# Splitting the RMS norm at two layer entries and reordering the spatial unit's work in a two-block transformer kernel

### What does this kernel compute?

```python
def rmsnorm(x, g):
    xf = x.astype(jnp.float32)
    y = xf * lax.rsqrt(jnp.mean(xf * xf, axis=-1, keepdims=True) + EPS)
    return y.astype(x.dtype) * g

def modulate(h, shift, scale):
    return h * (1 + scale) + shift

def gmlp_gate(u, v, ln_g, ln_b, w_s, b_s):
    B, n, _ = u.shape
    vn = layernorm(v, ln_g, ln_b).reshape(B, n // GM_CHUNK, GM_CHUNK, GM_GROUPS, GM_GW)
    mixed = jnp.einsum('gpq,bnqgc->bnpgc', w_s, vn) + jnp.swapaxes(b_s, 0, 1)[:, :, None]
    return u * mixed.reshape(B, n, BRANCH_W)
```

### What was edited?

- The RMS norm of both layer entries is split into context (256 tokens) and stream (512 tokens). Squares and sums of both, and for the context the whole norm with scale and shift, are moved ahead of the block change: into the end of the first block for the first layer, behind the last expert's work for the second. Behind the change stay, for the stream, root, reciprocal, product, scale and shift.
- In the first block's end VectorE takes 5 of the 8 final affine tiles of ScalarE. At the end of the first layer the context's expert sums come ahead of the stream's.
- The scale vectors (`layer_scalars`) are made ahead of the block change too.
- Spatial unit: the statistics of v come ahead of the additions of u's first pair, its root between u's two pairs, and in the last layer all four mixes stand together, each in its own bank of PSUM.
- The weight sums of v (`slab_sums` on GpSimd) stay where they were, behind the block change.

The diff, cut to its core:

```diff
+    def layer_scalars(step, l):
+        V = nc.vector
+        for sg, m, g in ((SG1, 1, "g_norm1"), (SG2, 4, "g_norm2")):
+            step(V.scalar_tensor_tensor(...))
+    def rms_mean(pe, bank, sq, cn, k, ready, made):
+        wt(pe, ready, k + 1)
+        mm = pe.matmul(PS[:, bank, 0:cn], ones_d, at(sq, cn), start=(k == 0), stop=(k == KT - 1))
+        if k == KT - 1:
+            inc(mm, made)
+    def ctx_root(act, bank):
+        wt(act, "ln_csum", 1)
+        inc(nc.scalar.activation(at(RMS_C, CTX), PS[:, bank, 0:CTX], ACT.Sqrt, bias=sb(EPS + 2, 1)), "ln_csd")
+    def ctx_inverse(dve, step):
+        wt(dve, "ln_csd", 1)
+        step(nc.vector.reciprocal(at(RMS_C, CTX), at(RMS_C, CTX)))
+    def ctx_norm(k):
+        inc(nc.vector.tensor_tensor(at(HB + k * T2, CTX), at(X2 + k * T2, CTX), at(RMS_C, CTX), ALU.mult), "ln_cnorm")
+    def ctx_modulated(act, l, k):
+        wt(act, "ln_cnorm", k + 1)
+        y = at(HB + k * T2, CTX)
+        nc.scalar.activation(y, y, ACT.Identity, bias=at(MODS[l] + 2 * k + 1, 1), scale=at(SG1 + 2 * k + 1, 1))
...
@@ layer entry, TensorE
-            ln_pe(pe, xk, T2, [(S("mod_ready"), base.get("mod_ready", 0) + 1)], center=False)
@@ spatial unit, TensorE
-                if g >= 2:
+                if g >= 2 and not last:
                     wt(pe, "gm_done", g - 1)
-                    b = 4 + g % 2 * 2 + n // 4
+                    b = 4 + g if last else 4 + g % 2 * 2 + n // 4
             def first_mixes():
-                mix(0)
-                mix(1)
+                for g in range(4 if last else 2):
+                    mix(g)
...
@@ end of the first layer, TensorE
-                turn_sums(range(CTX // P, T2 // P))
                 turn_sums(range(CTX // P))
+                scatter_c(N_EXP // 4 - 1)
+                turn_sums(range(CTX // P, T2 // P), lambda i: rms_mean(pe, 0, hb(i), CTX, i, "ln_csq", "ln_csum"))
-                scatter_x(N_EXP // 2 - 1)
-                scatter_c(N_EXP // 4 - 1)
+                scatter_x(N_EXP // 2 - 1, lambda i: square_sum(i - 2))
+                for k in range(KT - 2, KT):
+                    square_sum(k)
@@ layer entry, ScalarE
-            ln_act(act, xk, hb, T2, EPS + 2, lambda k: modulated(SG1, 0, k, both), center=False, ...)
+            wt(act, "ln_xsum", 0)
+            nc.scalar.activation(at(RMS_X, SEQ), PS[:, X_BANK, :], ACT.Sqrt, bias=sb(EPS + 2, 1)).then_inc(S("ln_sd"), 1)
+            for k in range(KT):
+                act.wait_ge(S("ln_norm"), n_norm * KT + k + 1)
+                modulated(SG1, 0, k, both[1:]).then_inc(S("ln_out"), 1)
@@ end of the first layer, ScalarE
+                for k in range(KT):
+                    wt(act, "moe_res", KT + k + 1)
+                    inc(nc.scalar.activation(at(hb(k), CTX), at(xk(k), CTX), ACT.Square), "ln_csq")
+                ctx_root(act, 0)
+                for k in range(KT):
+                    wt(act, "moe_res", 3 * KT + k + 1)
+                    inc(nc.scalar.activation(at(hb(k) + CTX, SEQ), at(xk(k) + CTX, SEQ), ACT.Square), "ln_xsq")
+                    ctx_modulated(act, l + 1, k)
@@ layer entry, VectorE (the scale vectors taken out, then)
-            ln_dve(dve, step, xk, hb, T2, center=False)
+            step(V.reciprocal(at(RMS_X, SEQ), at(RMS_X, SEQ)))
+            for k in range(KT):
+                V.tensor_tensor(at(hb(k) + CTX, SEQ), at(xk(k) + CTX, SEQ), at(RMS_X, SEQ), ALU.mult).then_inc(S("ln_norm"), 1)
@@ spatial unit, VectorE
-            seven_adds(dve, u7[0], proj_parts, plain(YC, 0, q0, hn))
             for n in range(nt):
                 wt(dve, "v_made", len(v7))
                 step(V.bn_stats(stats[:, 6 * n:6 * n + 6], at(VR + n * BW, BW)))
...
-            seven_adds(dve, u7[1], proj_parts, plain(YC, 1, q0, hn))
+            seven_adds(dve, u7[0], proj_parts, plain(YC, 0, q0, hn))
             wt(dve, "gm_sd", 1)
             step(V.reciprocal(mv[:, :, 1], mv[:, :, 1]))
...
+            seven_adds(dve, u7[1], proj_parts, plain(YC, 1, q0, hn))
@@ end of the first block, TensorE
-        ln_pe(pe, hk, T1, [(S("res2"), KT), (S("ctx_taken"), KT - 2)], total=total_of(2))
+        for k in range(5):
+            ctx_mean(k)
+        ln_pe(pe, hk, T1, [(S("res2"), KT), (S("ctx_taken"), KT - 2)], total=total_of(2),
+              between=lambda: [ctx_mean(k) for k in range(5, KT)])
+        for k in range(KT):
+            rms_mean(pe, X_BANK, HB + k * T2 + CTX, SEQ, k, "ln_xsq", "ln_xsum")
@@ end of the first block, ScalarE
+        for k in range(KT):
+            ctx_modulated(act, 0, k)
+        for k in range(KT):
+            act.wait_ge(S("ln_norm"), n_ln * KT + k + 1)
+            inc(nc.scalar.activation(at(HB + k * T2 + CTX, SEQ), at(hk(k) + N_META, SEQ), ACT.Square,
+                                     bias=pc("ln2_b", k), scale=pc("ln2_g", k)), "ln_xsq")
+        for k in range(N_AFF, KT):
+            nc.scalar.activation(at(X2 + k * T2 + CTX, SEQ), at(hk(k) + N_META, SEQ), ACT.Identity,
+                                 bias=pc("ln2_b", k), scale=pc("ln2_g", k))
@@ end of the first block, VectorE
+        ctx_inverse(dve, step)
+        for k in range(KT):
+            ctx_norm(k)
...
+        for k in range(N_AFF):
+            dve.wait_ge(S("ln_norm"), n_ln * KT + k + 1)
+            V.tensor_scalar(at(X2 + k * T2 + CTX, SEQ), at(hk(k) + N_META, SEQ), pc("ln2_g", k), pc("ln2_b", k),
+                            ALU.mult, ALU.add)
```

More of the change, by code:

```diff
@@ L633, in stat, with ln_pe @@
         return PS[:, b:b + 2, 0:t // 2]
-    def ln_pe(pe, x, t, pre, center=True, total=None):
+    def ln_pe(pe, x, t, pre, center=True, total=None, between=None):
         n = ln_n["pe"]
@@ L652, in ln_pe @@
             pe.nop().then_inc(S("ln_sum"), 1)
+        if between:
+            between()
         for k in range(KT):
@@ L716, in build @@
     LNB2 = [SCR + 4096, SCR + 4096 + 2 * T2]
+    RMS_C = SCR + 4096 + 2 * T2
+    RMS_X = RMS_C + CTX
+    X_BANK = 4
     dve_steps = [0]
@@ L729, in spread, with value_sums @@
         return ap.rearrange("p (c n) -> p c n", c=n)
+    def layer_scalars(step, l):
+        V = nc.vector
+        for sg, m, g in ((SG1, 1, "g_norm1"), (SG2, 4, "g_norm2")):
+            step(V.scalar_tensor_tensor(
+                out=at(sg, KT * 2).rearrange("p (k v) -> p k v", v=2),
+                in0=at(MODS[l] + m * KT * 2, KT * 2).rearrange("p (k v) -> p k v", v=2), scalar=1.0,
+                in1=at(col[f"{g}{l}"], KT).unsqueeze(2).to_broadcast([P, KT, 2]), op0=ALU.add, op1=ALU.mult))
+        lam_init = 0.8 - 0.6 * float(np.exp(-0.3 * l))
+        step(V.tensor_scalar(at(SUBC, 1), pc(f"subln{l}"), 1.0 - lam_init, ROOT_SCALE, ALU.mult, ALU.mult))
+        step.done()
+    def rms_mean(pe, bank, sq, cn, k, ready, made):
[9 more added lines that the diff above has]
+        step(nc.vector.reciprocal(at(RMS_C, CTX), at(RMS_C, CTX)))
+        step.done()
+    def ctx_norm(k):
[4 more added lines that the diff above has]
+        nc.scalar.activation(y, y, ACT.Identity, bias=at(MODS[l] + 2 * k + 1, 1), scale=at(SG1 + 2 * k + 1, 1))
+    def value_sums(l):
+        return lambda p: [at(KR + i * 8 * P, 8 * P).rearrange("p (k n) -> p k n", n=2 * P) for i in range(3)]
     def attention_units(l):
@@ L752, in first_slabs @@
         for n, c in (("v", 7), ("u", 6)):
-            stream(sp, f"{n}{l}", cols(view(I["w_in_2"][l]), c * BW))
+            stream(sp, f"{n}{l}", cols(view(I["w_in_2"][l]), c * BW),
+                   pre=[(S("ln_csum"), 1)] if l == 0 and n == "u" else ())
     def layer(l):
@@ L875, in layer @@
         assert ATT_SCALE == 2.0 ** -3
-        n_norm = [ln_n["pe"]]
+        n_norm, n_out = 3 + l, 2 + l
         HT = HB + KT * T2
@@ L1015, in _ @@
                 seven_products(pe, p, of_slab(KR), h7, early_q, 2 * P, near_set, tokens=n,
-                               first=None if n else ln_tile(n_norm[0]))
+                               first=None if n else ln_tile(n_out))
             wt(pe, "small_in", 16 * n_small)
@@ L1040, in first_mixes @@
             def first_mixes():
-                mix(0)
-                mix(1)
+                for g in range(4 if last else 2):
+                    mix(g)
             for n, p in enumerate(qa7):
                 seven_products(pe, p, of_pair(EARLY_S), h7, early_q, hn, near_set, between=first_mixes if n else None)
-            mix(2)
-            mix(3)
+            if not last:
+                mix(2)
+                mix(3)
             for n, p in enumerate(va7):
@@ L1323, in scatter_c, with turn_sums @@
                 scatter(YEC[0], PTGC, "spread_c", 0, CTX)
-            def turn_sums(tiles):
+            def turn_sums(tiles, beside=None):
                 nonlocal n_res
@@ L1333, in turn_sums @@
                     inc(tr, "scattered")
+                    if beside:
+                        beside(i)
                 n_res += KT
@@ L1447, in _, with square_sum @@
             else:
-                scatter_x(N_EXP // 2 - 1)
```

(102 more changed lines are left out.)

### What did one profiled run look like?

One profiled execution on the slowest core, in us unless ns is written; L12 is line 12 of the kernel. 1 busy time (PEld: TensorE's weight loads), 2 busy tenths in 40 slices (PEclk: granted clock), 3 DMA queues, 4 the chain that ended last, 5 costly groups with the idle time before them and its releaser, 6 DMA issues. The chain is left out here.

```text
span 4296.2 us, 65511 instructions
## 1 busy us (share of the span) xinstructions
PE 4016.1 (93%) x28448; PEld 2715.9 (63%) x28448; DVE 1671.8 (39%) x2580; ACT 1049.4 (24%) x2188; POOL 816.0 (19%) x640
## 2 busy tenths in 40 slices
PE   8999999999999799898999799999789999979888
PEld 6788889887888567566555443333576678833332
DVE  2685754364444332627434300000436364421102
ACT  2213422222110221616211311211215152221111
POOL 2100023123450021112233101110121234400000
PEclk9999999999999899999999899999999999989999
DMA  3684300122233112010112399998221102379997
GB/s 110 213 287 129 92 14 4 63 79 93 79 92 95 52 43 86 6 59 1 59 59 98 147 375 391 386 387 326 100 75 37 59 21 88 128 309 427 427 427 308
DMA packets 194193, 668.88 MB, mean 156 GB/s; under 512 B 11750, under 2 KB 75942, under 8 KB 169334
## 3 DMA queue, kind: packets, MB, share of 16 engines
q1 hardware_dynamic: 188022, 644.01, 39.8%
q0 software_dynamic: 5888, 20.70, 1.6%
HBM read 642.52 MB, written 22.15 MB: 155 GB/s over the span
## 5 line engine op out<-in xcount | busy, mean ns | idle before, releaser
L521 PE MATMUL psum<-arena 128*128 128x264 f32 (+2 forms) x7280 | 1833.6, 414 | 50.0 <-ACT arena L1456 18.8
L521 PEld LDWEIGHTS psum<-arena 128*128 128x128 f32 x7280 | 1383.8, 191 | 495.5 <-issue 45.9
L1345 PE MATMUL psum<-arena 128*64 128x512 f32 x3072 | 697.4, 601 | 44.0 <-DMA arena<-in_w_e 39.7
L1345 PEld LDWEIGHTS psum<-arena 128*64 128x64 f32 x3072 | 211.6, 137 | 467.1 <-issue 425.4
L553 ACT ACTIVATE arena<-psum 128x256 f32<-128x256 f32 (+2 forms) x405 | 169.7, 419 | 925.3 <-PE psum L521 891.2
L452 POOL TENSOR_TENSOR arena<-arena 128x512 f32<-128x512 f32 (+1 forms) x114 | 162.3, 1423 | 1041.3 <-PE psum L521 1041.3
L2298 DVE TENSOR_TENSOR arena<-arena,psum 128x512 f32<-128x512 f32 x32 | 22.0, 688 | 789.0 <-PE psum L1353 534.1
L382 PE MATMUL psum<-arena 128*128 128x265 f32 (+2 forms) x1120 | 256.1, 386 | 3.3 <-ACT arena L2971 3.3
L382 PEld LDWEIGHTS psum<-arena 128*128 128x128 f32 (+1 forms) x1120 | 208.7, 188 | 43.0 <-ACT arena L2971 3.7
L2733 PE MATMUL psum<-arena 64*64 64x64 f32 x7424 | 225.7, 219 | 8.6 <-issue 4.5
L2733 PEld LDWEIGHTS psum<-arena 64*64 64x64 f32 x7424 | 223.9, 135 | 11.6 <-issue 8.8
(11 more groups left out here) (395 smaller groups left out, 3908.6 us busy)
## 6 DMA issues: line engine op xcount, KB each, us to landing
arena<-in_w_e SPq DMA_DIRECT2D x192, 2048.0 KB, 12.9
arena<-in_w_in SPq DMA_DIRECT2D x38, 2048.0 KB, 8.0
arena<-in_w_ada SPq DMA_DIRECT2D x24, 2048.0 KB, 8.3
arena<-in_ffn_up SPq DMA_DIRECT2D x22, 1024.0 KB, 7.6
arena<-in_w_branch SPq DMA_DIRECT2D x6, 2048.0 KB, 7.8
arena<-in_ffn_down SPq DMA_DIRECT2D x8, 1408.0 KB, 8.5
arena<-in_w_in SPq DMA_DIRECT2D x16, 512.0 KB, 4.5
arena<-in_w_out SPq DMA_DIRECT2D x4, 2048.0 KB, 8.5
```

The costliest lines, as they stand in the source:

```text
L521: mm = pe.matmul(PS[:, bank, 0:cn], loaded, moved, start=fresh and k == 0, stop=k == h - 1, skip_group_check=not fresh)
L1345: mm = pe.matmul(PS[c * HD:c * HD + HD, b + (m > 0), :], x(kk), w[:, k, c * BW:c * BW + BW], start=(kk == 0), stop=(kk == KT - 1))
```

### How long did it take before?

| | value |
|---|---|
| time, median of 3 runs | 4304.48 us (4302.36 to 4306.15) |
| the profiled execution's own time | 4298.43 us |
| its span in the trace | 4296.2 us |
| PE busy | 4016.1 us (93%) |
| DVE busy | 1671.8 us (39%) |
| ACT busy | 1049.4 us (24%) |
| POOL busy | 816.0 us (19%) |
| PE idle before L656 (sums of squares), ended by ACT L691, all norms | 59.6 us, 30 times |
| PE idle before L521 (seven products), ended by ACT L1456 (scale and shift of the RMS norm) | 18.8 us, 6 times |
| PE idle before L1036 (mix), ended by DVE L1947 | 9.2 us, 3 times |

### What was expected?

TensorE bounds the kernel but idles at both layer entries. Entries 24 us, third mix 10 and smaller waits about 2 sum to -36 us, taken as -34 because waits seldom vanish whole: 4270 us, range 4256 to 4286.

### What happened to the run time?

| | before | after |
|---|---|---|
| time, median | 4303.99 us (4302.36 to 4306.15, 4 runs) | 4259.72 us (4257.39 to 4260.92, 4 runs) |
| the profiled execution's own time | 4298.43 us | 4260.17 us |
| span in the trace | 4296.2 us | 4258.4 us |

The ratio is 0.99, 95% interval 0.9885 to 0.9914: the kernel became 44.3 us faster. The spans in the two traces are only 37.8 us apart, mainly because the profiled execution of before was 5.6 us faster than its own median. The traces also hold 3 us the other way that the change did not make: the last result of the first block was taken at 1452.19 us before and at 1455.18 us after, and the same lag is there 140 us earlier, ahead of anything that the change touches.

The account below looks back on a forecast made before the run.

Parts of the forecast that it names:

- the net of the entries: Both layer entries: 19 + 20 us saved behind the block changes, less 9 and 6 us added ahead, 24 us.
- What bounded the entries: Both layer entries: TensorE idles behind a ScalarE, TensorE, ScalarE, VectorE, ScalarE chain, 34.0 and 35.4 us, to become 15 us.
- GpSimd beside VectorE: Behind the block change: GpSimd's four weight sums, 9.3 us, now run beside a busy VectorE; 1 us more allowed.
- The work ahead of the change: Added sums: +9 us at the first layer's end, nearly all on the path; +6 us at the first block's end.
- the context's part: End of the first block: the context's share of the added work hides; the stream's sums follow the last norm.
- The eight context tiles: Ahead of the block change: TensorE's sums of eight context tiles cost 3.5 us.
- The eight stream tiles: Ahead of the block change: TensorE's sums of eight stream tiles cost 7.1 us.
- the third mix: Second layer's spatial unit: it no longer waits 8.51 us nor runs at half speed; -10 us.
- smaller waits: Around the second layer's spatial unit: about 2 us of smaller waits go.
- The way to the other side: Entries: half-clock sums (+21 us each), GpSimd's sums doubled, holding the products; time stays about 4306 us; same 0.03, slower 0.02.

### Why was the prediction right, and which of its terms were off?

The kernel took 4259.72 us instead of 4303.99 us; 4270 us had been forecast, 4256 to 4286 as the range. The direction and what bounds the two entries were right; the gain was forecast 10 us too small, and three terms were mis-sized. Two of the misses partly cancel: behind the two block changes 39 us were to be saved and 35.4 us were, up to the unbroken products; the work put ahead of them was to cost 15 us and cost 8.7 us. So the net of the entries, 24 us forecast and 28.6 us measured, is nearer than its terms; 2.0 us of the 28.6 us are TensorE's clock, told below, and no term of the forecast. Point by point:

**What bounded the entries: right.** The forecast said that TensorE stands idle behind a chain of ScalarE, TensorE, ScalarE, VectorE and ScalarE from the block change on. From the change to unbroken products the changed kernel takes 17.5 us in the first layer and 16.5 us in the second, where it had taken 35.4 and 34.0 us. The forecast had 15 us. Squaring and summing is gone from there, the reciprocal fell from 4.95 to 3.35 us (forecast 3.3), and the 2.42 us of scale vectors are out of the chain.

**GpSimd beside VectorE: seen, but mis-sized.** One microsecond had been allowed for it. It costs 4.7 us in the second layer. While GpSimd adds weight blocks (2.34 us each), VectorE's two-input products do not advance: the first ones take up to 2.83 us each instead of 0.68, eight take 9.79 us instead of 4.90, and GpSimd's own additions stretch from 2.34 to 2.80 us. With these weight additions moved ahead of the block change in the second layer alone, the eight products took 4.91 us there and still 9.72 us in the first layer, and the second entry became 4.7 us shorter. The Trainium skill says on the page "SBUF — State Buffer", section "Who interferes with whom", that a VectorE instruction with two inputs in SBUF contends with a GpSimd instruction that reads SBUF, and that this contention is an exclusive lock. The trace agrees: products and additions take turns at 2.75 us, one product for each addition. The same section of the Trainium skill says that a VectorE instruction with at most one SBUF input, outside the two-port modes, does not contend. The trace agrees here too: the reciprocal, which has one input, took 3.35 us with GpSimd busy and 3.35 us with GpSimd idle.

**The work ahead of the change: over-sized.** The forecast priced the added sums at 9 us at the end of the first layer and 6 us at the end of the first block. The first block's end, from its last result to the block change, grew by 3.2 us (27.1 to 30.4 us). With the stream's sums taken back behind the change it was 26.8 us: the context's part hid, as forecast, and the stream's sums cost 3.6 us. At the end of the first layer all added work cost 5.5 us (27.8 to 33.3 us). The term that was mis-sized is the sums' TensorE time, which the forecast added in full. TensorE and VectorE take turns there, with waits of up to 0.9 us. The eight context tiles, priced at 3.5 us, made the stream's transposes 1.0 us longer (7.8 instead of 6.8 us). The eight stream tiles, priced at 7.1 us, cost 4.5 us: from the first scatter product of the stream to the block change the changed kernel takes 15.2 us and the kernel with the stream's sums put back 10.7 us, both at a granted clock of 1.00. Most of the difference to 7.1 us is a tail: without the sums TensorE was done 2.1 us ahead of the block change, with them 0.3 us. In the old kernel this scatter ran at a mean granted clock of 0.84.

**The spatial unit: right in sum, wrong in its parts.** Forecast -10 us for the third mix and -2 us for smaller waits; measured -13.7 us in the two stretches, and -13.3 us with the unit's reordering alone in the old kernel (4286.32 us, ratio 0.9964, 0.9952 to 0.9975). But with the four mixes put together alone, the second layer's stretch fell by only 5.0 us: the wait of 8.51 us went, and 3.4 us came back behind it, because VectorE does the four gating steps ahead of the additions for the next projection. The other 8.2 us came from the order of the statistics, 4.2 us in the second layer and 4.0 us in the first: the root of v's variance now stands between u's two pairs, and TensorE's waits for VectorE's additions of the first qa pair, 2.7 us in the second layer and 3.0 us in the first, are gone, as is one of 1.7 us for GpSimd in the second.

**The main cause of the outcome.** TensorE's idle time behind the two block changes became shorter, because part of the norm's chain is now done ahead of them: the two entries give 28.6 us of the profiled difference, the spatial unit 13.7 us. Nearly all of the 28.6 us comes from taking the context's third of the norm and the scale vectors out of that chain. With these alone ahead (the stream's squares and sums put back behind the change) the first entry (from the first block's end to the end of v) takes 83.0 instead of 97.4 us and the second (from the experts' end to the end of v) 70.7 instead of 82.6 us, together 26.4 us less, and the whole kernel, with the unit reordered, took 4260.79 us (ratio 0.9906, 0.9889 to 0.9922). The stream's sums ahead as well gave 2.2 us more in the first layer and nothing in the second, where the stretch is 70.7 us with either place. There, moving the stream's sums cost 3.5 us ahead of the change (33.3 instead of 29.8 us) and saved 3.5 us behind it (37.4 instead of 40.9 us). Behind the change GpSimd no longer has the squares and sums to hide behind and falls onto VectorE's products. Only with GpSimd's additions moved ahead too does the second entry get shorter, to 66.0 us (4252.39 us for the kernel). In the first layer TensorE runs the sums behind the change at a granted clock of 0.72 on average (9.86 us for what takes 7.13 us at 1.00 in the second layer), so they cost more there. The clock gave 2.0 us of the first entry's gain: in the old kernel it was 0.50 under v's first products, behind 8.40 us of idling, and the 152 products behind them took 35.06 us; in the changed kernel the granted clock was 1.00 from the first of the 152 on, and they took 33.05 us.

**The way to the other side.** It had the sums ahead at half clock and GpSimd's additions at twice their time. Neither came in that size: the sixteen instructions of the stream's sums in the first block took 9.11 us at a mean granted clock of 0.78, those at the end of the first layer ran at 1.00, and two of GpSimd's four additions stretched by a fifth.

**What stays open.** The spans in the traces differ by 37.8 us, the medians by 44.3 us. 5.6 us of this is the old kernel's profiled execution, faster than its median; no stretch can be named for it. So part of the 10 us by which the forecast was too small has no stretch either. Which of the context's third and the scale vectors gives how much was not run apart, nor were the new entries without the reordered unit. The old trace shows ScalarE's squares starting 2.8 us behind the change, with the scale vectors ahead of them (3047.30 to 3050.14 us), and in the kernel with the stream's sums behind the change they start at once.

### What carries over to other kernels?

Work moved out of a critical stretch may have been the cover for another engine's work: ask what ran beside it, and what that runs beside now. Here GpSimd's additions had been free behind eight squares and sums, and cost 4.7 us beside VectorE's two-input products. Before pricing work that is put into an earlier stretch, look for the gaps of the engine that gets it, and for the time at its end in which that engine is done and others are not: of about 10.6 us of added sums at the end of the first layer 5.5 us showed in the time.

### What did the runs show of the hardware?

Eight VectorE products of 128x512 float32 with both inputs in the on-chip arena took 4.90 us alone (0.68 us each, slightly overlapping) and 9.79 us beside GpSimd additions of 128x1024, single products up to 2.83 us; the additions went from 2.34 to 2.80 us. Started the other way round, with the products over and VectorE adding token blocks, GpSimd's first addition took 3.20 us, and VectorE's token additions of 128x1024 took up to 3.36 us, where the first of them, mostly ahead of GpSimd's start, had taken 1.22 us. A reciprocal of 128x512 took 3.35 us in both surroundings. The alternation, one product for each addition, was not expected; one microsecond in all had been allowed for the two engines.

TensorE's granted clock was 0.50 for 10.2 us behind 8.40 us of idling at the old kernel's first entry, and 0.81 on average behind 8.40 us of idling at its second. The sixteen products of the stream's sums took 7.13 us at a granted clock of 1.00 and 9.86 us at 0.72.
